# Moving VectorE's finish of the Z projection groups into the queue of rotation pieces, in an eight-core hybrid attention layer

## Chip, cores and metric

One Trainium2 chip, 8 NeuronCores, one launch. Batch b is computed by cores 2b and 2b+1, which share no data. The time is that of the slowest core in device microseconds (us); the figure of a kernel is the median of its runs.

## What is computed

The reference, cut to what matters here (4 sequences of 4096 tokens, width 2048, head dimension 128, 8 MoBA heads and 8 FoX heads):

```
h = rmsnorm(x); proj = h @ w_in            # q, k, v, z of both branches, two gates ga, gb
oa = moba_attention(rope(qa), rope(ka), va)   # top 3 past blocks of 256 keys and the own one
ob = fox_attention(qb, kb, vb, log_sigmoid(fb + b_f))
mixed = sigmoid(ga) * ((oa * silu(za)) @ w_branch_a) + sigmoid(gb) * ((ob * silu(zb)) @ w_branch_b)
x = x + mixed @ w_out
x = x + (p @ w_ple_up) * sigmoid(rmsnorm(x) @ w_ple_gate)
out = rmsnorm(x)
```

What the change touches is silu(z). With t = tanh(z/2), the kernel forms (t + 1) * z, which is 2 silu(z); the factor 2 is taken out by a column of 2.0 in V, which doubles the softmax denominator.

## The kernel before

**Work and cores.** The 32 chunks of 128 tokens are cut into nine tiles (TILES). Even cores own the first five tiles (19 chunks), odd cores the last four (13 chunks, tiles of 512, 384, 384 and 384 tokens) and also project keys and values of the first 19 chunks. A class Side (from line 33) lays the whole program of a core kind out by hand as one list of items; each engine's program walks the same list in order and issues what is its own. So the place of an item in the list is its place in every engine's queue.

**Groups.** A projection group (kind, head, tile, j) of kind K, Q, Z, G (gates), V or Kc is 16 matmuls of 128 contraction rows into one PSUM bank (line 1342; V groups line 1339). A group may be cut into parts ("U" items with lo and hi, `part`, line 232) that are laid between other work. `close_group` (line 196) runs where the last part stands. What empties the bank depends on the kind: ScalarE copies K and V, VectorE scales Q of the FoX heads (line 1820), gates get ScalarE's tanh (line 1583) and GpSimd's scaling (line 2125). **A Z group** gets ScalarE's tanh of half the group into a float32 buffer of two (line 1583, semaphore a_z), and then VectorE's finish: one scalar_tensor_tensor with the tanh buffer and the PSUM bank as inputs and ZS in bf16 as output (line 1828, semaphore v_z). v_z frees the bank for TensorE and the tanh buffer for ScalarE; GpSimd waits for it where it multiplies the attention output with ZS (line 2134).

**Rotation pieces.** K and Q groups of the MoBA heads (8 to 15) need the rotary embedding: three pieces, ("R", g, 0), ("R", g, 1) and ("R", g, 2), on VectorE (lines 1752, 1754, 1755) and a last sum on GpSimd (line 2116). `close_group` puts these pieces into a list `turning`. `turn_pieces(1)` takes one entry from its head (piece 2 goes with piece 1) and is called once in every step; without a number it empties the list. It is also emptied at once outside the windows, where a ("KB", i, 0) mark stands, and as far as needed when a bank is opened again (`open_slot`, line 175).

**Windows.** After the opening stage (norms, first projections, on odd cores all context keys) come 16 windows, one for each head: first the eight FoX heads (windows 0 to 7), then the eight MoBA heads (windows 8 to 15). A window of an odd core has 110 steps, one for each key tile and query tile. In the step of n the list has, in this order (`windows`, line 571): the scores of step n+3 ("S": TensorE line 1367; in FoX windows VectorE adds the decay row at line 1874 and ScalarE takes the exponential at line 1636; in MoBA windows ScalarE alone at line 1640), the masks of step n+2 ("M": VectorE lines 1889, 1894), one entry of `turning`, then some three matmuls of the projection work of this window, then PV of step n (TensorE line 1389). At the end of a query tile VectorE normalizes it ("O": lines 1908, 1912). Scores use banks 0 to 2, so in FoX windows the score matmul of step n waits until VectorE has done the addition of step n-3 (v_S). Projection groups take banks 5 to 7 in turn, so a bank comes back with the third group after.

**What the projection work of a window is.** Window i carries K, Q and Z of head i+1 for each tile in the order K, Q of all tiles, then Z of all tiles, then V or gate groups. So 15 windows have Z groups, four each on odd cores: 60; the four of head 0 lie ahead of the windows. In windows 7 to 14 the block means of the keys ("KB" marks: eight reductions, line 1928, and a scaling, line 1935), the block scores ("SE": TensorE line 1400) and the selection ("SV": line 1945 and after) are laid in among and behind the Z groups.

In the program before, VectorE's finish of a Z group stands at the place of the group's last part: behind S of step n+3 and ahead of PV of step n and S of step n+4.

After the windows come the branch products (line 1430), the output projection (1440), and the last gate stage (1479).

Of the kernel before, what the change touches and what calls it, by code (L numbers as in the profile page):

```python
# [12 lines left out]
ALU = mybir.AluOpType  # L13
# [27 lines left out]
class Side:  # L41
# [154 lines left out]
    def close_group(self, g):  # L196
        kind, a, t, j = g
        if kind in ("K", "Kc", "Q"):
            if a >= 8:
                r = len(self.rope)  # L200
                self.rope[g] = r
                if kind == "Kc":
                    self.n_rs = r + 1
                if g in self.tab_of:
                    x = self.tab_of[g]
                    self.tab_left[x] -= 1
                    if self.tab_left[x] == 0:
                        self.tab_end[x] = 3 * r + 3
                self.close_slot(g, "v_rp", 3 * r + 3)
                self.turning += [("R", g, 0), ("R", g, 1), ("R", g, 2)]  # L210
            else:
                self.close_slot(g, "v_ev" if kind == "Q" else "a_ev")
            if kind == "Kc":
                self.kst[g] = len(self.kst)
        elif kind == "Z":
            self.zg[g] = len(self.zg_free)
            self.z_tiles += 1
            self.zcount[g] = self.z_tiles
            self.zg_free.append(("v_z", self.z_tiles))
            self.close_slot(g, "v_z", self.z_tiles)  # L220
        elif kind == "G":
            self.zg[g] = len(self.zg_free)
            self.gates[g] = len(self.gates)
            self.zg_free.append(("p_sg", len(self.gates)))
            self.close_slot(g, "a_ev")
        else:
            if j == 0:
                self.vtile[(a, t)] = len(self.vtile)
                self.vgroup_end[a] = len(self.vtile)
            self.close_slot(g, "a_ev")  # L230
# [524 lines left out]
def build_program():  # L755
# [65 lines left out]
    ps = [es.enter_context(nc.psum_tensor("ps%d" % i, [128, 512], F32)) for i in range(8)]  # L821
# [13 lines left out]
    def sem(name):  # L835
        sems[name] = es.enter_context(nc.semaphore(name))
        return sems[name]
# [53 lines left out]
    a_z = sem("a_z")  # L891
    v_z = sem("v_z")
# [14 lines left out]
    p_gt = sem("p_gt")  # L907
# [118 lines left out]
    def local(P, t):  # L1026

        return (P.chunk(t) - P.c0) * 128
# [694 lines left out]
    def vector_program(e, P, B):  # L1723
# [34 lines left out]
        for it in P.items:  # L1758
            kind = it[0]
            if kind == "XS":  # L1760
                _k, t, k = it
                w = NORM[t][2] * 128
                for half in range(2):
                    x = 2 * k + half
# [10 lines left out]
            elif kind == "XN":  # L1775
                x = it[1]
                t, j, n = NORM[x]
                w = n * 128
                pk = ps[P.bank[it]]
# [3 lines left out]
                for c in range(NCH):  # L1783
                    e.scalar_tensor_tensor(out=B.hT[t][:, c, j * 128:j * 128 + w],  # L1784
                                           in0=B.x_quarter(x, c // 4)[:, (c % 4) * w:(c % 4 + 1) * w],
                                           scalar=gn[:, c:c + 1], in1=pk[:, 0:w], op0=ALU.mult, op1=ALU.mult).then_inc(v_xn, 1)
            elif kind == "F":
                t = it[1]
                c, n = TILES[t]
                s = P.done[it]  # L1790
                if t == 0:
# [3 lines left out]
                                in1=bfb[:].unsqueeze(1).broadcast_to([128, n, 8]), op=ALU.add).then_inc(v_ev, 1)  # L1795
            elif kind == "CC":
                s = P.done[it]
                nk = P.nk
                pk = ps[P.bank[it]]
# [4 lines left out]
                for h in range(8):  # L1804
                    e.tensor_tensor_scan(out=B.incl[:, h, 0:nk], data0=onesr[:, 0:nk], data1=tot[:, h, :], initial=zero1[:],
                                         op0=ALU.mult, op1=ALU.add).then_inc(v_cc, 1)
# [4 lines left out]
            elif kind == "U" and it[3] == NCH:  # L1811
                g = it[1]
                gk, a, t, j = g
                w = P.width(t)
                s = P.done[g]
                pk = ps[P.bank[g]]
                if gk == "Q" and a < 8:
                    q = local(P, t)
                    e.wait_ge(pe_g, s)
                    e.tensor_scalar(out=B.Q[a % 2][:, q:q + w], in0=pk[:, 0:w], scalar1=QSCALE, scalar2=None,  # L1820
                                    op0=ALU.mult).then_inc(v_ev, 1)
                elif gk == "Z":
                    q = local(P, t)
                    x = P.zg[g]
                    e.wait_ge(a_z, P.zcount[g])
                    if a >= 2:
                        e.wait_ge(p_gt, P.nt * (a - 1))
                    e.scalar_tensor_tensor(out=B.ZS[a % 2][:, q:q + w], in0=B.tz[x % 2][:, 0:w], scalar=1.0, in1=pk[:, 0:w],
                                           op0=ALU.add, op1=ALU.mult).then_inc(v_z, 1)
            elif kind == "R" and it[2] < 2:  # L1830
                rotate(it[1], it[2])
            elif kind == "R" and it[1][0] == "Kc":
                g = it[1]
                x = P.kst[g]
                w = P.width(g[2])
# [4 lines left out]
            elif kind == "TA":  # L1840
                _k, t, k = it
                w = P.width(t)
# [18 lines left out]
            elif kind == "S":  # L1861
                n = it[1]
                i, t, kt = P.steps[n]
                if i >= 8:
                    continue
                w = P.width(t)
# [9 lines left out]
            elif kind == "M":  # L1876
                n = it[1]
                i, t, kt = P.steps[n]
                a, nq = TILES[t]
                w = P.width(t)  # L1880
# [10 lines left out]
                if kt < 2 * nb and c_lo < w:  # L1891
                    x = P.piece[i, t, kt // 8]
# [3 lines left out]
            elif kind == "O":  # L1896
                o = it[1]
                i, t = P.qtiles[o]
# [10 lines left out]
                for k, (b, j0, m) in enumerate(P.obank[o]):  # L1909
# [3 lines left out]
                                    in1=B.rden[:, j0:j0 + m].unsqueeze(2).broadcast_to([128, m, 128]),  # L1913
                                    op=ALU.mult).then_inc(v_On, 1)
            elif kind == "KB":
                _k, i, k = it
# [14 lines left out]
                if k == 7:  # L1931
                    e.wait_ge(v_kb, P.n_kb * (i - 7) - 1)
                    if i > 8:
                        e.wait_ge(pe_g, P.done["SE", i - 1])
                    e.tensor_scalar(out=B.kbarb[:, 0:nb], in0=B.kb32[:, 0:nb], scalar1=1.0 / 256, scalar2=None,
                                    op0=ALU.mult).then_inc(v_kb, 1)
            elif kind == "SV":
                _k, i, k = it
                nm = P.n_masked
                if k == 0:  # L1940
                    s = P.done["SE", i]
                    e.wait_ge(pe_g, s)
                    if i > 8:
                        e.wait_ge(v_sel, 2 * (i - 8))
                    e.tensor_tensor(out=B.gsb[:, 0:nm, :], in0=ps[P.bank["SE", i]][:, 0:16 * nm].rearrange("p (m b) -> p m b", b=16),
                                    in1=past[:, 0:16 * nm].rearrange("p (m b) -> p m b", b=16), op=ALU.add).then_inc(v_gs, 1)
# [5 lines left out]
                else:  # L1952
# [3 lines left out]
                    for half in range(2):  # L1956
                        m0, m1 = P.halves[half]
                        e.tensor_tensor(out=B.selb[:, half * 128:(half + 1) * 128].rearrange("p (b m) -> p m b", m=8)[:, 0:m1 - m0, :],
                                        in0=B.gsb[:, m0:m1, :], in1=B.m8[:, m0:m1, 3:4].broadcast_to([128, m1 - m0, 16]),
# [3 lines left out]
        for n in range(16):  # L1963
            e.wait_ge(d_sgl[n % 2], 16 * (n // 2 + 1))
            for tt, t in enumerate(P.own):
                u = nt * n + tt
                w = P.width(t)
                q = local(P, t)
                for which, dst in ((1, tb), (0, ta)):
                    e.wait_ge(pe_ya, 2 * u + 2 - which)  # L1970
                    if u >= 2:
                        e.wait_ge(p_mix, u - 1)
                    e.tensor_tensor(out=dst[u % 2][:, 0:w], in0=ps[(2 * u + 1 - which) % 8][:, 0:w],  # L1973
                                    in1=sgl[n % 2][:, which, q:q + w], op=ALU.mult).then_inc(v_ta, 1)
# [76 lines left out]
        x = xt[(no - 1) % 3][:, 1536:2048]  # L2051
# [127 lines left out]
    block.tensor(by_core(tensor_program))  # L2179
    block.scalar(by_core(scalar_program))  # L2180
    block.vector(by_core(vector_program))
    block.gpsimd(by_core(gpsimd_program))
    es.close()
# [76 lines left out]
```

## Time and profile before

| what | us |
|---|---|
| median of 3 runs | 2915.08 (2913.4 to 2916.37) |
| profiled execution, its own time | 2911.76 |
| its span, slowest core (core 5) | 2910.2 |
| spans of the odd cores 1, 3, 5, 7 | 2907.4, 2909.3, 2910.2, 2908.9 |
| spans of the even cores 0, 2, 4, 6 | 2851.1, 2846.9, 2841.8, 2843.4 |
| busy on core 5: PE, VectorE, ScalarE, GpSimd | 2828.4, 1666.1, 1388.2, 477.0 |

The profile is one execution, seen on the slowest core. PE is TensorE's matmul, PEld its weight load, DVE VectorE, ACT ScalarE, POOL GpSimd. A matmul is pipelined: its reported duration has the way through the array in it, so successive matmuls overlap in the records, and a small stall can vanish under the modelled end of the matmul ahead of it. Starts of successive matmuls show it all the same. A row such as "[1.26 <-ACT arena L1583]" says that the engine was idle for 1.26 us before the instruction and that the instruction of line 1583 on ACT ended that.

### The profile page before, as it was taken

How to read it: one execution, taken by the hardware profiler on the slowest of the kernel's cores; microseconds unless marked ns; L12 is line 12 of the kernel's file. 1: busy time of each engine (PE TensorE's matmuls, PEld its weight loads, DVE VectorE, ACT ScalarE, POOL GpSimd, SP SyncE). 2: the span in 40 equal slices, each digit the busy share in tenths (PEclk: the TensorE clock that was granted, in tenths of full speed). 3: DMA queues.
4: the chain of work that ended last, by engine and by line, in shares of the span. 5: the costliest groups of instructions: out<-in, count | busy, mean ns of one | idle time of the engine just before them, and what ended most of it. 6: DMA issues, size and time to landing. Idle time of an engine off the chain costs nothing.

```text
span 2910.2 us, 64469 instructions; the slowest of 8 cores (2841.8 to 2910.2 us)
## 1 busy us (share of the span) xinstructions
PE 2828.4 (97%) x19082; PEld 1595.5 (55%) x19082; DVE 1666.1 (57%) x3370; ACT 1388.2 (48%) x2590; POOL 477.0 (16%) x593
## 2 busy tenths in 40 slices
PE   5999999999999999999999999999999999999998
PEld 2444444445666666666566666666666555544443
DVE  5745444425777667776886776687574234333333
ACT  3533210015777777777666655655666300133333
POOL 0000000000111110011221221222122133222222
PEclk9999999999999999999999999999999999999999
DMA  7474544444444544345456554665666667754332
GB/s 203 174 197 134 140 99 115 121 106 101 80 90 96 110 88 84 85 79 106 90 118 130 131 126 124 136 140 131 139 131 146 193 198 215 230 152 106 110 112 89
DMA packets 270256, 374.98 MB, mean 129 GB/s; under 512 B 97472, under 2 KB 219328, under 8 KB 261824
## 3 DMA queue, kind: packets, MB, share of 16 engines
q1 hardware_dynamic: 213520, 260.15, 30.8%
q0 software_dynamic: 26432, 94.29, 19.9%
q10 hardware_dynamic: 29968, 16.32, 2.0%
q8 instruction: 179, 2.93, 0.4%
q14 instruction: 157, 1.29, 0.2%
HBM read 380.95 MB, written 97.12 MB: 164 GB/s over the span
## 4 chain that ended last, share of the span: by engine, by line
PE 89%; DVE 4%; DMA 2%; issue 2%; ACT 1%; SPq 0%; DVEq 0%; POOL 0%; ACTq 0%; POOLq 0%
PE ps L1342 36%; PE ps L1339 15%; PE ps L1389 10%; PE ps L1367 9%; PE ps L1430 6%; PE ps L1479 6%; PE ps L1440 5%; DVE arena L1770 1%; DVE arena L1894 1%; DVE arena L1784 1%; PE ps L1489 1%; DMA arena<-MK_s 1%; DMA arena<-PG_s 1%; DMA MT_s<-arena 1%; DVE arena L1874 0%
## 5 line engine op out<-in xcount | busy, mean ns | idle before, releaser
L1342 PE MATMUL ps<-arena 128*128 128x384 bf16 (+1 forms) x6400 | 1417.7, 346 | 3.6 <-DMA arena<-w_main 3.0
L1342 PEld LDWEIGHTS ps<-arena 128*128 128x128 bf16 x6400 | 622.5, 98 | 410.7 <-issue 14.7
L1636 ACT ACTIVATE arena<-arena 128x384 bf16<-128x384 f32 (+3 forms) x880 | 534.2, 622 | 219.2 <-DVE arena L1874 183.1
L1389 PEld LDWEIGHTS ps<-arena 128*128 128x128 bf16 x5408 | 443.8, 98 | 333.2 <-issue 53.4
L1389 PE MATMUL ps<-arena 128*128 128x129 bf16 x5408 | 596.1, 221 | 19.8 <-DVE arena L1894 10.2
L1640 ACT ACTIVATE arena<-ps 128x384 bf16<-128x384 f32 (+3 forms) x880 | 438.9, 499 | 320.7 <-PE ps L1367 318.9
L1367 PE MATMUL ps<-arena 128*128 128x384 bf16 (+3 forms) x1760 | 581.4, 331 | 6.1 <-DVE arena L1874 5.5
L1874 DVE TENSOR_TENSOR arena<-ps,arena 128x384 f32<-128x384 f32 (+3 forms) x880 | 489.9, 566 | 169.0 <-PE ps L1367 161.6
L1339 PE MATMUL ps<-arena 128*128 128x512 bf16 x2048 | 495.9, 384 | 9.9 <-DMA arena<-w_v 5.4
L1894 DVE TENSOR_TENSOR arena<-arena 128x384 bf16<-128x384 bf16 (+2 forms) x832 | 363.8, 454 | 210.5 <-ACT arena L1640 195.0
L1339 PEld LDWEIGHTS ps<-arena 128*128 128x128 bf16 x2048 | 201.2, 99 | 215.2 <-issue 25.1
L1575 ACT ACTIVATE arena<-ps 128x512 bf16<-128x512 f32 x128 | 75.3, 597 | 328.5 <-PE ps L1339 328.5
L2079 POOL DMA_DIRECT2D arena<-w_main x96 | 55.0, 574 | 907.9 <-PE ps L1342 888.4
L1479 PE MATMUL ps<-arena 128*128 128x512 bf16 x832 | 188.1, 379 | 1.8 <-DMA arena<-PG_s 1.8
L1367 PEld LDWEIGHTS ps<-arena 128*128 128x128 bf16 x1760 | 172.5, 98 | 15.3 <-issue 8.7
L1430 PE MATMUL ps<-arena 128*128 128x384 bf16 (+1 forms) x1024 | 180.2, 339 | 0.0
L1669 ACT ACTIVATE arena<-arena 128x512 bf16<-128x512 f32 x52 | 32.8, 631 | 296.0 <-DVE arena L1980 295.6
L1440 PE MATMUL ps<-arena 128*128 128x512 bf16 x768 | 167.9, 379 | 0.3 <-DVE arena L1980 0.3
L1973 DVE TENSOR_TENSOR arena<-ps,arena 128x384 f32<-128x384 f32 (+1 forms) x128 | 75.7, 591 | 137.8 <-PE ps L1430 120.2
L1430 PEld LDWEIGHTS ps<-arena 128*128 128x128 bf16 x1024 | 100.2, 98 | 79.9
L2125 POOL TENSOR_SCALAR arena<-arena 128x384 bf16<-128x384 f32 (+1 forms) x128 | 68.9, 539 | 429.1 <-ACT arena L1583 413.2
L1479 PEld LDWEIGHTS ps<-arena 128*128 128x128 bf16 x832 | 81.3, 98 | 100.2 <-issue 2.4
(116 smaller groups left out, 1705.0 us busy)
## 6 DMA issues: line engine op xcount, KB each, us to landing
arena<-w_main POOLq DMA_DIRECT2D x96, 512.0 KB, 6.9
arena<-MK_s SPq DMA_DIRECT2D x80, 384.0 KB, 5.9
arena<-V_s SPq DMA_DIRECT2D x16, 1032.0 KB, 6.6
arena<-w_v POOLq DMA_DIRECT2D x32, 512.0 KB, 10.3
arena<-x_T SPq DMA_DIRECT2D x16, 1024.0 KB, 8.8
arena<-x_tok SPq DMA_DIRECT2D x13, 1024.0 KB, 5.4
arena<-x_T SPq DMA_DIRECT2D x16, 768.0 KB, 6.8
out<-arena SPq DMA_DIRECT2D x12, 1024.0 KB, 3.9
```

Source lines behind the costliest of these rows:

```text
L1339: ins = e.matmul(pk[:], lhsT=B.hT[t][:, c, j * 128:(j + 1) * 128], rhs=B.wv[:, c, :], start=(c == 0), stop=(c == NCH - 1))
L1342: ins = e.matmul(pk[:, 0:w], lhsT=B.wk[P.wk[gk, a] % 3][:, c, :], rhs=B.hT[t][:, c, :], start=(c == 0), stop=(c == NCH - 1))
L1367: e.matmul(ps[n % 3][:, c_lo:w], lhsT=B.KT[par][:, kt * 128:(kt + 1) * 128], rhs=B.Q[par][:, q + c_lo:q + w], start=True, stop=True).then_ ...
L1389: ins = e.matmul(ps[b][:, col:col + 129], lhsT=B.PT[n % 6][:, j * 128:(j + 1) * 128], rhs=B.V[par][:, kt, :], start=(kt == 0 and j == j0), ...
L1430: ins = e.matmul(ps[u % 8][:, 0:w], lhsT=wabr[x % 3][:, 8 * which + c, :], rhs=B.GTr[:, 8 * (1 - which) + c, local(P, t):local(P, t) + w], ...
L1440: ins = e.matmul(ps[b][:], lhsT=rows, rhs=WOr[:, c, b * 512:(b + 1) * 512], start=(c == 0), stop=(c == NCH - 1))
L1479: ins = e.matmul(ps[4 + 2 * (b % 2)][:], lhsT=lhs[:, c, :], rhs=PGr[:, c, b * 512:(b + 1) * 512], start=(c == 0), stop=(c == NCH - 1))
L1636: e.activation(out=B.PT[n % 6][:, c_lo:w], in_=B.Sp[n % 3][:, c_lo:w], func=AF.Exp, bias=B.ccol[:, i, kt:kt + 1], scale=1.0).then_inc(a_P, 1)
L1640: e.activation(out=B.PT[n % 6][:, c_lo:w], in_=ps[n % 3][:, c_lo:w], func=AF.Exp, scale=QSCALE).then_inc(a_P, 1)
L1874: e.tensor_tensor(out=B.Sp[n % 3][:, c_lo:w], in0=ps[n % 3][:, c_lo:w], in1=B.crow[o % 3][:, c_lo:w], op=ALU.add).then_inc(v_S, 1)
L1894: e.tensor_tensor(out=PT[:, c_lo:w], in0=PT[:, c_lo:w], in1=B.mask[x % P.mask_ring][:, (kt // 2) % 4, c_lo:w], op=ALU.min).then_inc(v_M, 1)
L1973: e.tensor_tensor(out=dst[u % 2][:, 0:w], in0=ps[(2 * u + 1 - which) % 8][:, 0:w], in1=sgl[n % 2][:, which, q:q + w], op=ALU.mult).then_in ...
```

## The change

The finish of a Z group is no longer issued where the group's last part stands. `close_group` appends an entry ("ZE", g, 0) to `turning`, and VectorE issues the same waits and the same instruction where that entry is taken out:

```diff
         elif kind == "Z":
...
             self.zg_free.append(("v_z", self.z_tiles))
             self.close_slot(g, "v_z", self.z_tiles)
+            self.turning.append(("ZE", g, 0))
...
-                elif gk == "Z":
-                    q = local(P, t)
-                    x = P.zg[g]
-                    e.wait_ge(a_z, P.zcount[g])
-                    if a >= 2:
-                        e.wait_ge(p_gt, P.nt * (a - 1))
-                    e.scalar_tensor_tensor(out=B.ZS[a % 2][:, q:q + w], in0=B.tz[x % 2][:, 0:w], scalar=1.0, in1=pk[:, 0:w],
-                                           op0=ALU.add, op1=ALU.mult).then_inc(v_z, 1)
+            elif kind == "ZE":
+                g = it[1]
+                _k, a, t, _j = g
+                w = P.width(t)
+                pk = ps[P.bank[g]]
+                q = local(P, t)
+                x = P.zg[g]
+                e.wait_ge(a_z, P.zcount[g])
+                if a >= 2:
+                    e.wait_ge(p_gt, P.nt * (a - 1))
+                e.scalar_tensor_tensor(out=B.ZS[a % 2][:, q:q + w], in0=B.tz[x % 2][:, 0:w], scalar=1.0, in1=pk[:, 0:w],
+                                       op0=ALU.add, op1=ALU.mult).then_inc(v_z, 1)
```

## Rows read from the trace of the kernel before

**Rows 1.** The page: busy time of the engines.

```profile
PE 2828.4 (97%) x19082; PEld 1595.5 (55%) x19082; DVE 1666.1 (57%) x3370; ACT 1388.2 (48%) x2590; POOL 477.0 (16%) x593
```

**Rows 2.** Spans and clock of an even and an odd core.

```profile
core 0: 2851.1 us, clock 0.992
...
core 5: 2910.2 us, clock 0.994
```

**Rows 3.** Core 5, PE's waits within 682 to 2296 us (total, times, longest).

```profile
PE ps L1389 <- DVE arena L1894: 10.2, 11, 5.6
...
PE ps L1367 <- DVE arena L1874: 5.5, 7, 1.9
```

**Rows 4.** Core 5, the Z finish of line 1828, whole span.

```profile
L1828 DVE SCALAR_TENSOR_TENSOR arena<-arena,ps x64: 546/555/689, 672.7 to 2159.0; 128x384 bf16<-128x384 f32 x48, 128x512 bf16<-128x512 f32 x16
...
  ACT arena L1583: 66.4, 54
```

**Rows 5.** Core 5, timeline of window 1 around a Z finish.

```profile
827.43 0.33 PE L1367 MATMUL ps<-arena 128*128 128x384 bf16 x1
...
827.76 0.47 ACT L1583 ACTIVATE arena<-ps 128x384 f32<-128x384 f32 x1
...
828.25 0.33 PE L1367 MATMUL ps<-arena 128*128 128x384 bf16 x1
...
828.40 0.56 DVE L1828 SCALAR_TENSOR_TENSOR arena<-arena,ps 128x384 bf16<-128x384 f32 x1 [1.34 <-ACT arena L1583]
...
828.87 2.57 DVE L1874 TENSOR_TENSOR arena<-ps,arena 128x384 f32<-128x384 f32 x5
...
829.57 0.32 PE L1367 MATMUL ps<-arena 128*128 128x384 bf16 x1 [0.33 <-DVE arena L1874]
```

**Rows 6.** Core 5, waits of PE and PEld within 822 to 841 us (window 1).

```profile
PE ps L1367 <- DVE arena L1874: 0.3, 1, 0.3
...
PEld ps L1389 <- issue: 0.7, 2, 0.4
PEld ps L1367 <- issue: 0.7, 2, 0.5
```

**Rows 7.** Core 5, waits of PE and PEld within 1429 to 1450 us (window 7).

```profile
PE ps L1367 <- DVE arena L1874: 4.1, 3, 1.9
...
PEld ps L1367 <- issue: 5.2, 6, 2.1
```

**Rows 8.** Core 5, timeline of window 7 around its third Z finish.

```profile
1440.25 0.68 DVE L1928 TENSOR_REDUCE arena<-arena 128x2 f32<-128x512 bf16 x1
1440.85 0.55 DVE L1874 TENSOR_TENSOR arena<-ps,arena 128x384 f32<-128x384 f32 x1
...
1442.66 0.56 DVE L1828 SCALAR_TENSOR_TENSOR arena<-arena,ps 128x384 bf16<-128x384 f32 x1 [1.26 <-ACT arena L1583]
1443.13 0.41 DVE L1928 TENSOR_REDUCE arena<-arena 128x1 f32<-128x256 bf16 x1
1443.65 0.18 DVE L1935 TENSOR_SCALAR arena<-arena 128x15 bf16<-128x15 f32 x1
...
1444.53 0.32 PE L1367 MATMUL ps<-arena 128*128 128x384 bf16 x1 [1.94 <-DVE arena L1874]
```

**Rows 9.** Core 5, waits of PE and PEld within 2039 to 2054 us (window 13).

```profile
PE ps L1400 <- DVE arena L1935: 0.4, 1, 0.4
PEld ps L1400 <- issue: 0.7, 1, 0.7
```

**Rows 10.** Core 5, VectorE's mask minimum of line 1894, and one beside line 2134 of POOL.

```profile
L1894 DVE TENSOR_TENSOR arena<-arena x832: 211/359/1568, 1483.3 to 2295.0; 128x384 bf16<-128x384 bf16 x126, 128x512 bf16<-128x512 bf16 x31, 128x256 bf16<-128x256 bf16 x7, 128x128 bf16<-128x128 bf16 x3
...
1543.95 1.50 DVE L1894 TENSOR_TENSOR arena<-arena 128x384 bf16<-128x384 bf16 x1
...
1544.30 0.92 POOL L2134 TENSOR_TENSOR arena<-arena 128x384 bf16<-128x384 bf16 x1
```

**Rows 11.** Core 5, VectorE's longest wait in window 15.

```profile
2269.92 0.63 DVE L1894 TENSOR_TENSOR arena<-arena 128x384 bf16<-128x384 bf16 x2 [8.75 <-DMA arena<-MK_s]
```

## Prediction

> **What bounds the kernel now.** I read the page first: TensorE is busy 2828.4 of 2910.2 us [rows 1], and no other engine reaches 60%. Then the spans: an odd core ends at 2910.2 us, an even one at 2851.1 [rows 2], and the other six pair up in the same way. So only what the change does on an odd core can move the time, and an even core would have to lose some 59 us before it counted. Third, the waits of TensorE within the 16 windows: they are short and all on VectorE, through the score matmul that waits for an addition two or three steps back (5.5 us) and through PV that waits for a mask (10.2 us) [rows 3]. The reader should see that this is the whole stock from which a change of VectorE's order can draw: tens of microseconds, not hundreds. Fourth, the instruction that is moved: 64 Z finishes, and VectorE stood idle for 66.4 us ahead of 54 of them, until ScalarE's tanh came [rows 4]. That is 1.2 us each. VectorE has idle time to spare, so the 66.4 us are not the gain. The gain is what TensorE loses through them.
>
> How it loses is in the timeline [rows 5]. The tanh starts at 827.76 and VectorE, which had nothing else that it was allowed to issue, sits idle for 1.34 us until 828.40. The score matmul of 827.43 has long been ready for its addition, but the addition stands behind the Z finish and starts at 828.87. Four more additions have piled up by then (five in 2.57 us, 0.50 apart). The starts of the score matmuls show the price: 827.43, 828.25, then 829.57 instead of 829.07. The pace of a step is 0.82 us, this one took 1.32, so 0.50 us are lost, of which the record shows 0.33 as idle.
>
> **How much TensorE loses around the Z finishes.** The profile brackets it. Idle time past the modelled end of a matmul is too little (it hides what lies under that end); the weight load's idle time is too much (a load that comes 0.2 us late can cost nothing). For the four Z groups of window 1 these are 0.3 us, and 1.4 us plus a third line of 0.2 [rows 6]; windows 0 to 6 have this pattern seven times, and sum to 1.5 and 9.6 us. Window 7, where the block-mean reductions lie among the same additions, has 4.1 us, and 5.2 on the largest line of its weight loads [rows 7], 7.3 on all four. In windows 8 to 14 the scores no longer pass VectorE; window 13 is typical with 0.4 and 0.7 us, at the block-score matmul that waits for the key means [rows 9], and the seven sum to 1.6 and 7.9. In all 7.2 and 24.8 us. Between them I counted as in the example: each distance between starts of matmuls against the undisturbed one of that width (0.163 us for 384 columns, 0.216 for 512, 0.057 for 129), summed over what follows a Z finish within 3.2 us. This gives 6.9 us for windows 0 to 6, 6.0 for window 7 and 4.1 for windows 8 to 14, 17.0 in all. I take this count, since it is the only one of the three in which nothing is hidden or counted twice.
>
> **What the change does, part by part.**
>
> *Removed:* the wait for tanh at the end of the group. Behind it on VectorE stood S of step n+4 and M of step n+3; both can now go as soon as their own inputs are there. Sixty of the 64 finishes move; the four ahead of the windows do not, since there the queue is emptied at once.
>
> *Added:* nothing is computed anew: 60 times the same instruction of 0.555 us (0.69 at 512 columns) [rows 4], the same two waits, no DMA, no semaphore. The finish now stands behind S of n+4 and M of n+3, one step later. It passes no item of SP's queue and none of GpSimd's that waits for it: line 2134 wants it a whole window later. At its new place the wait for tanh is mostly over: an addition takes 0.50 us of the 1.26 to 1.34.
>
> *Windows 0 to 6 (28 finishes).* Had the new order held in the example, the addition would start when the score is there, about 827.9, and the finish at 828.5; the first addition ends about 0.9 us earlier, the later ones still 0.4. The largest single stall of this kind is 0.5 to 0.6 us. So I let nine tenths of 6.9 go: **6.3 us**. The tenth that I keep is for finishes that meet the end of a query tile, where lines 1908 and 1912 add 0.7 to 1.0 us of VectorE work.
>
> *Window 7 (4 finishes).* Here VectorE is behind already: every step wants an addition, and every 1.1 us a reduction of 0.68 [rows 8]. TensorE then gains exactly as much idle time of VectorE as can be filled. Ahead of the third finish there are 1.26 us of idle (add 1440.85, exponential, tanh, finish 1442.66), and TensorE pays with 1.94 us [rows 8]. The last reduction (0.41), the scaling (0.18) and one addition (0.50) can now go into it: 1.1 us. The second finish can be covered by a reduction and an addition, 1.2 us. The first has only an addition, 0.5. Behind the fourth lies a single stall of 0.3 us. Sum **3.1 us**, not the 6.0 that are lost: the rest is VectorE's own work. What is late next is the addition itself.
>
> *Windows 8 to 14 (28 finishes).* Half of the 4.1 us is the block-score matmul behind the key means [rows 9]; nearly all the rest is PV behind a mask that stood behind the last Z finish. Both waits get shorter by more than they cost now. I take **3.5 us**.
>
> *What is costed at nothing.* The bank and the tanh buffer are given back some 1 to 2 us later. The bank is opened again by the third group after and the buffer by the second, and Z groups follow each other every 4 to 5 us, so some 8 us cover it. The 5.6 us that TensorE waits in window 15 for a mask load (VectorE idle for 8.75) [rows 11] have no Z finish near and stay. The even cores have 59 us of cover. After the windows nothing changes.
>
> *Sum:* 6.3 + 3.1 + 3.5 = **12.9 us**. The profiled execution took 2911.76 us and should become 2898.9; the median shown is 3.3 us above it, so the median becomes 2915.1 − 12.9 = **2902.2 us**. The ends: if only the idle time past modelled ends came back, 7.2 us; if all that the weight loads show, 24.8.
>
> *A rule weighed.* In the trace additions that stand in a row start 0.50 us apart though each is recorded with 0.555 [rows 5, 4]. The Trainium skill, "VectorE: DVE Perf Modes", section "The DRAIN you can't avoid", has it that the next operation starts only once the pipeline is empty. By that rule window 7 would fill 0.05 us more of each gap and the sum would be 13.1; the trace has the shorter distance, and the measurement decides.
>
> **The rivals.**
>
> *Nothing to measure.* The stalls go but the time is not kept: the pile of additions is as long as before, a finish later, and TensorE waits at the next score matmul; or the time won is given back at a transfer. For it: VectorE's total work is the same, and in window 7 it is the limit. Against it: outside window 7 it needs 0.50 us of each 0.82 and can catch up. If only half of the lower end were kept, 3.6 us, the median would be 2911.5.
>
> *More than forecast.* All 17.0 us go, and some stalls just outside my 3.2 us with them, up to 19: 2896. It is the upper part of the same case.
>
> *Slower.* In windows 8 to 14 the mask minimum of step n+3 moves ahead of the finish, and so may meet work of GpSimd that it missed before. Its duration is 0.36 us in the median, 1.57 at most, and 1.50 where line 2134 ran beside it [rows 10]: up to 1.2 us each. If all 28 met and all of it fell on TensorE, that would be 33.6 us; with the 9.4 of the FoX windows still won, the time would be 2939.3. It decides from (12.9 + 5.8) / 1.2, some 16 meetings more than are lost. Against it: line 2134 runs four times in a window, so moved minima meet it or leave it about equally often. The Trainium skill, "SBUF — State Buffer", section "Who interferes with whom", says that a VectorE instruction with two SBUF inputs is held for the whole of a GpSimd instruction that reads SBUF; the row of 1.50 us agrees.
>
> *The change does nothing.* The entry could be taken out in the same step as before. The list excludes it in the windows: `turn_pieces(1)` stands ahead of the step's projection work, so an entry made there waits for the next step, unless a key-mean mark or a reopened bank empties the queue.
>
> **How the numbers follow.** A measurement of this kernel can tell about 0.2%, 5.8 us, from no change. The forecast case, more than 5.8 us saved: 0.84. Nothing to measure: 0.12, most of it just short of that bound. Slower through GpSimd: 0.04; the case that nothing is moved adds nothing that I can count. The range goes from 19 us saved to 3.6 us saved, 2896 to 2911.5: it takes in the 17.0 of the whole count with a little for what lies outside it, the 7.2 of the lower end, and the upper part of the second case. The 24.8 is left out, since it counts loads that cost nothing.
>
> **What would show it.** VectorE's idle time ahead of the Z finish falls from 66.4 us to under 35, and what remains of it has no reader. In windows 0 to 6 the wait of the score matmul for line 1874 after a Z finish is gone. In window 7 the 4.1 us fall to 1 to 2 us. The wait of the block-score matmul (0.4 us in window 13) is gone. The 8.75 us in window 15 stay. It would be wrong if TensorE's starts in the windows show the same lost time at other places, or if line 1894 shows many more long ones than now.

## Result, and the profile after

The changed kernel is a little faster: the ratio to the kernel before is 0.9965, with a 95% interval of 0.9955 to 0.9975 (medians 2906.34 and 2914.11 us of 22 runs each). That is 10.2 us less, between 7.3 and 13.1; forecast were 12.9, inside that interval. Some runs of every kernel here are slow, with a granted clock well below 0.99 on one die or on both, and all ratios and all spans of timed runs are of the fast runs alone. Instructions, bytes and packets are as before; only the order on VectorE differs.

The page of the profiled execution (slowest core 1), TensorE's and VectorE's busy time and the two groups of matmuls that had waited for VectorE:

```profile
PE 2821.4 (97%) x19082; PEld 1597.3 (55%) x19082; DVE 1669.9 (57%) x3370; ACT 1385.9 (48%) x2590; POOL 476.6 (16%) x593
...
L1390 PE MATMUL ps<-arena 128*128 128x129 bf16 x5408 | 596.1, 221 | 19.3 <-DVE arena L1899 10.3
...
L1368 PE MATMUL ps<-arena 128*128 128x384 bf16 (+3 forms) x1760 | 581.4, 330 | 1.6 <-DVE arena L1879 1.5
```

VectorE's work is nearly the same as in [rows 1]. The idle time of TensorE ahead of the score matmuls fell from 5.5 us [rows 3] to 1.5 (1.5 on core 5 too); that ahead of PV did not fall. Spans of all cores, which answer to [rows 2]:

```profile
core 0: 2838.0 us, clock 0.997
core 1: 2905.7 us, clock 0.992
core 2: 2872.1 us, clock 0.989
core 3: 2904.9 us, clock 0.993
core 4: 2859.3 us, clock 0.993
core 5: 2894.0 us, clock 0.995
core 6: 2858.1 us, clock 0.991
core 7: 2900.4 us, clock 0.994
```

The odd cores agree less than before. In the two profiles they lay within 3 us and now lie within 12, and the time is the slowest one's. In the timed runs the slowest and the fastest odd core are 8.6 us apart in the mean with the change, and 5.3 to 7.6 us without it. The line of the Z finish on core 5, which answers to [rows 4]:

```profile
L1833 DVE SCALAR_TENSOR_TENSOR arena<-arena,ps x64: 544/555/689, 668.3 to 2142.1; 128x384 bf16<-128x384 f32 x48, 128x512 bf16<-128x512 f32 x16
...
  ACT arena L1584: 25.4, 43
```

The wait for the tanh is 25.4 us in 43 places, where it was 66.4 in 54. The timeline of core 5 at the same Z finish as in [rows 5]:

```profile
821.25 0.33 PE L1368 MATMUL ps<-arena 128*128 128x384 bf16 x1
...
821.47 0.47 ACT L1584 ACTIVATE arena<-ps 128x384 f32<-128x384 f32 x1
...
822.07 0.33 PE L1368 MATMUL ps<-arena 128*128 128x384 bf16 x1
822.11 0.56 DVE L1833 SCALAR_TENSOR_TENSOR arena<-arena,ps 128x384 bf16<-128x384 f32 x1 [0.83 <-ACT arena L1584]
...
822.58 1.02 DVE L1879 TENSOR_TENSOR arena<-ps,arena 128x384 f32<-128x384 f32 x2
...
822.89 0.33 PE L1368 MATMUL ps<-arena 128*128 128x384 bf16 x1
```

The wait is still 0.83 us, but two additions pile up behind it and not five, and the score matmuls keep their pace: 821.25, 822.07, 822.89. The whole stretch of the four Z groups of this window (815 to 834 us) has no wait of TensorE's matmuls or weight loads any more, where [rows 6] had 0.3 us of the first and 1.4 of the second. The third Z finish of window 7, as in [rows 8], and TensorE's waits from 1415 to 1437 us, which answer to [rows 7]:

```profile
1427.95 0.55 DVE L1879 TENSOR_TENSOR arena<-ps,arena 128x384 f32<-128x384 f32 x1
...
1428.41 0.41 DVE L1933 TENSOR_REDUCE arena<-arena 128x1 f32<-128x256 bf16 x1
...
1428.93 0.18 DVE L1940 TENSOR_SCALAR arena<-arena 128x15 bf16<-128x15 f32 x1
1429.11 0.56 DVE L1879 TENSOR_TENSOR arena<-ps,arena 128x384 f32<-128x384 f32 x1
...
1429.76 0.55 DVE L1833 SCALAR_TENSOR_TENSOR arena<-arena,ps 128x384 bf16<-128x384 f32 x1
```

```profile
PE ps L1368 <- DVE arena L1879: 1.0, 2, 0.8
PE ps L1390 <- DVE arena L1894: 1.0, 1, 1.0
```

The reduction, the scaling and an addition now fill the 1.26 us. TensorE waits 1.0 us for additions, not 4.1.

**Where the time went, by windows.** The starts of the score matmuls give the length of each window (from the first start of a window to that of the next, and in window 15 to the last start; us). The four odd cores agree within 0.2 us in nearly all of windows 0 to 7, so one core stands for them:

```
window                0     1     2     3     4     5     6     7     9    10    11    12    13    14
before, core 5     93.4  98.1 100.6 105.8  98.3  98.2 100.5 104.9  99.0 103.2 107.4  97.6 107.2  97.5
after, core 5      92.0  96.8 100.0 105.0  97.1  97.0 100.0 101.3  98.7 102.7 106.8  97.2 106.6  96.8

window 8, cores 1 3 5 7    before  99.2  99.2  99.3  99.2   after  98.4 100.9 100.1 102.4
window 15, cores 1 3 5 7   before 100.5 100.4 102.2 102.7   after 102.1 106.7 102.8 104.8
```

From the unrounded lengths, windows 0 to 6 win 6.5 us in sum on cores 1, 3 and 7 (6.6 on the last) and 7.0 on core 5. Window 7 wins 3.6 (4.6 on core 1, where it was 105.8 us long before), windows 9 to 14 win 3.1, and window 8 0.8 on core 1. That is 14.1 us where nothing comes between, 14.5 with the windows of core 5. But window 8 is longer on the other three cores, window 12 is 1.3 us longer on core 7 than on the others (a mask load again), and window 15, which has no Z finish, is longer by 2.7 us in the mean. The opening, of which the change touches nothing, took 692.4 us on core 1 and 678 to 683 on the others.

At both places TensorE waits for VectorE, and VectorE for a mask load. First VectorE on core 3 of the kernel after, in windows 8 and 15 (in the kernel before, these waits were 1.18 and 8.41 us on this core):

```profile
1548.48 0.63 DVE L1899 TENSOR_TENSOR arena<-arena 128x384 bf16<-128x384 bf16 x2 [5.57 <-DMA arena<-MK_s]
```

```profile
2262.58 0.63 DVE L1899 TENSOR_TENSOR arena<-arena 128x384 bf16<-128x384 bf16 x2 [13.00 <-DMA arena<-MK_s]
```

Then the transfers around them on this core, from GpSimd's, SyncE's and ScalarE's timelines. In window 8 there are two casts and the mask load that VectorE waits for. That load is the second of the two in the SyncE row and is issued at 1532.6. The rows after them end with the us from issue to landing:

```profile
1526.78 6.17 SPq L1173 DMA_DIRECT2D arena<-MK_s  x2
...
1532.99 0.51 POOL L2072 DMA_DIRECT2D WO_s<-w_o  x1
...
1534.37 0.55 POOL L2074 DMA_DIRECT2D PG_s<-w_pg  x1
```

```profile
WO_s<-w_o POOLq DMA_DIRECT2D x1, 512.0 KB, 11.3
PG_s<-w_pg POOLq DMA_DIRECT2D x1, 512.0 KB, 13.4
arena<-MK_s SPq DMA_DIRECT2D x1, 384.0 KB, 15.8
```

The mask load is issued 0.4 us ahead of the first cast and lands at 1548.4, 0.6 us after the second; VectorE goes on at 1548.48. In the kernel before it is issued 0.4 us behind the second cast and takes 9.8 us. In window 15 there are two loads from GT_s and, 5.3 us behind the second, the mask load:

```profile
2233.53 0.95 ACTq L1617 DMA_DIRECT2D arena<-GT_s  x2
```

```profile
2239.33 0.37 SPq L1173 DMA_DIRECT2D arena<-MK_s  x1
```

```profile
arena<-MK_s SPq DMA_DIRECT2D x1, 384.0 KB, 23.2
```

The second load from GT_s lands 0.3 us before VectorE goes on at 2262.58. The same holds wherever these loads stand at step 55: on 28 odd cores of seven profiled kernels, VectorE's wait in window 15 ends between 0.1 us before and 1.6 us after the second of them has landed.

So there were two theories to part. Theory A: TensorE gets back, window by window, what the wait for the tanh held up. Theory B: the gain is mostly that of window 7. And beside them theory C: what is missing of the gain is taken by mask loads, by the core's own transfers ahead of them (C1) or by those of the even cores, which the change shifts too (C2).

### The profile page after: what moved, and what is told of

It is laid out like the page before. It is cut to its first block, busy times and chain, and to the rows that moved or that the text cites. A ratio compares the mean times of both kernels' runs of the same rounds, so it can differ in the third digit from the quotient of the medians.

```text
span 2905.7 us, 64469 instructions; the slowest of 8 cores (2838.0 to 2905.7 us)
## 1 busy us (share of the span) xinstructions
PE 2821.4 (97%) x19082; PEld 1597.3 (55%) x19082; DVE 1669.9 (57%) x3370; ACT 1385.9 (48%) x2590; POOL 476.6 (16%) x593
## 4 chain that ended last, share of the span: by engine, by line
PE 90%; DVE 4%; DMA 3%; issue 2%; ACT 1%; SPq 0%; DVEq 0%; POOL 0%; ACTq 0%; POOLq 0%
PE ps L1343 36%; PE ps L1340 15%; PE ps L1390 10%; PE ps L1368 10%; PE ps L1431 6%; PE ps L1480 6%; PE ps L1441 5%; DVE arena L1785 1%; DVE arena L1771 1%; DVE arena L1899 1%; DMA KT_s<-arena 1%; PE ps L1490 1%; DMA arena<-MK_s 1%; DMA arena<-PG_s 1%; DMA MT_s<-arena 1%
## 5 line engine op out<-in xcount | busy, mean ns | idle before, releaser
L1343 PEld LDWEIGHTS ps<-arena 128*128 128x128 bf16 x6400 | 622.9, 98 | 409.1 <-issue 12.9
L1899 DVE TENSOR_TENSOR arena<-arena 128x384 bf16<-128x384 bf16 (+2 forms) x832 | 363.1, 452 | 219.5 <-ACT arena L1641 205.4
```

The lines of the kernel that those rows point to most:

```text
L1343: ins = e.matmul(pk[:, 0:w], lhsT=B.wk[P.wk[gk, a] % 3][:, c, :], rhs=B.hT[t][:, c, :], start=(c == 0), stop=(c == NCH - 1))
L1899: e.tensor_tensor(out=PT[:, c_lo:w], in0=PT[:, c_lo:w], in1=B.mask[x % P.mask_ring][:, (kt // 2) % 4, c_lo:w], op=ALU.min).then_inc(v_M, 1)
```

## Experiments

### The two halves

Each ratio below is to the kernel before as it ran beside that experiment on the same chip.

`fox_only` and `moba_only` queue the finishes of heads 1 to 7 or 8 to 15 alone and issue the others at once (the cut is `fox_only`; `moba_only` has `a >= 8`):

```diff
-            self.turning.append(("ZE", g, 0))
+            if a < 8:
+                self.turning.append(("ZE", g, 0))
+            else:
+                self.items.append(("ZE", g, 0))
```

> Only the finishes of heads 1 to 7 (windows 0 to 6 on an odd core) go through the queue; those of heads 8 to 15 are issued where they were. Theory A (TensorE gets back what VectorE's wait for the tanh held up, window by window): windows 0 to 6 are as short as with the whole change, 6.9 us less than before (92.0, 96.8, 100.0, 105.0, 97.1, 97.0, 100.0 us), windows 7 to 14 are as before (104.9, 99.2, 99.0, 103.2, 107.4, 97.6, 107.2, 97.5). The median is some 6 us below before if nothing is given back. Theory B (most of the saving is in window 7, where VectorE is the limit, and what is won in windows 0 to 6 is given back by window 7): window 7 gets longer than 104.9 by several us, and the median is within 2 us of before.

Ratio 0.9974 (0.9950 to 0.9998), 7.6 us. Windows 0 to 6 are as with the whole change to 0.1 us on every odd core, windows 7, 9 to 11, 13 and 14 as before. Theory B falls: window 7 stays at 104.8 to 104.9 on three cores (105.7 on one, a length that one core of the kernel before has too). Window 8 has 99.5 to 100.9 us, where it should have been 99.2: the wait at three quarters of the window ("step 0.75") is here, and makes it 1.7 us longer on core 7, though the half that shortens window 8 is not. That part of theory C was wrong.

> Only the finishes of heads 8 to 15 (windows 7 to 14 on an odd core) go through the queue. Theory A: windows 0 to 6 as before (93.2 to 105.7 us), window 7 101.3 instead of 104.9, windows 9 to 14 each 0.3 to 0.7 us shorter, 3.0 in sum; the median some 5 to 7 us below before, less what windows 8 and 15 give back. If the gains of the two halves are independent, fox_only and moba_only add up to the whole change (10.2 us). Theory C (give-back at mask loads): the stall at step 0.75 of window 8, absent before and 1.7 to 2.5 us on three of four odd cores with the whole change, is there with this half alone, since it is this half that takes the 0.58 us stall at step 0.62 of window 8 away; in fox_only it is absent.

Ratio 0.9963 (0.9942 to 0.9983), 10.8 us. Windows 7 to 14 are those of the whole change, window 7 at 101.2 to 101.3, and window 8 is 98.3 to 98.4 on all four cores: VectorE still waits there, up to 2.4 us, but TensorE loses nothing by it. Window 15 has 100.0 to 101.8 us, no longer than before. VectorE's waits that are put down to mask loads on core 3, fox_only and then moba_only:

```profile
DVE arena L1902 <- DMA arena<-MK_s: 16.1, 3, 8.3
```

```profile
DVE arena L1902 <- DMA arena<-MK_s: 8.3, 1, 8.3
```

What differs in window 8 is when the awaited mask load is issued and lands, counted from the start of the window. In fox_only it is issued at 63.4 us, just behind the second cast (63.0), and lands at 75.4 to 76.8. In moba_only it is issued at 61.0, ahead of the first cast (61.4), and lands at 72.9 to 73.7, together with the second. With the whole change it is issued at 61.0 too, but the second cast and the mask load land later, at 73.4 to 76.8.

By the ratios the halves add to 18.4 us and together give 10 or 11, but each of these figures is uncertain by 3 to 9 us. The median of the spans of all four odd cores over the timed runs is steadier than the slowest core. It is 2907.1 us before, 2902.2 in fox_only, 2897.5 in moba_only and 2895.3 with the whole change (`after_again`, below): the halves add to 14.5, and together they give 11.8. In the window lengths they do add (6.5 and 7.7, against 14.1). The 2.7 us between the spans may be the mask loads of windows 8 and 15, or chance.

### Is there room at the new place?

`double_finish` issues each Z finish twice:

```diff
+                e.scalar_tensor_tensor(out=B.ZS[a % 2][:, q:q + w], in0=B.tz[x % 2][:, 0:w], scalar=1.0, in1=pk[:, 0:w],
+                                       op0=ALU.add, op1=ALU.mult).then_inc(v_zd, 1)
+                e.wait_ge(v_zd, P.zcount[g])
                 e.scalar_tensor_tensor(out=B.ZS[a % 2][:, q:q + w], in0=B.tz[x % 2][:, 0:w], scalar=1.0, in1=pk[:, 0:w],
```

> The whole change, with each Z finish issued twice (same inputs, same output, the second waits for the first): 64 times 0.55 to 0.7 us more of VectorE work at the new place. Theory A says that VectorE has room for it everywhere but in window 7: windows 0 to 6 lose at most 1 us each against the changed kernel (together 1 to 4), window 7 gets longer by about three times 0.6 = 1.8 us (from 101.3 to about 103), windows 9 to 14 by 0.2 each. Rival: the new place is itself tight, and the second finish is lost almost whole in each FoX window, 4 times 0.6 us, 2.4 us a window; then windows 0 to 6 are longer than before the change.

Ratio 1.0001 (0.9971 to 1.0032): the whole gain is gone. Windows 0 to 6 are 93.7, 98.3, 100.7, 105.8, 98.7, 98.4 and 100.7 us, 8.5 more than with the change and 2 more than before it; window 7 is 104.0, 2.7 more; windows 9 to 14 are 6.7 more in sum, and window 8 is 100.4 to 101.1. Theory A had allowed 1 to 4 us for windows 0 to 6 and 0.2 for each of windows 9 to 14, so its picture of a VectorE with room was wrong by a factor of two to eight in the first and of five in the second. The second finish starts 0.66 us after the first (0.79 at 512 columns), of which 0.10 is its wait for the first. It costs TensorE 0.3 us in a FoX window (8.5 / 28) and as much in windows 9 to 14, not nothing and not the whole of the rival; in window 7 it costs all of it (2.7, for 3 times 0.66 and once 0.79). TensorE's waits in the windows, core 5:

```profile
PE ps L1391 <- DVE arena L1903: 13.2, 17, 6.0
...
PE ps L1369 <- DVE arena L1883: 5.5, 13, 1.4
PE ps L1402 <- DVE arena L1944: 3.0, 4, 0.9
```

The second line is the one that the change had brought from 5.5 to 1.5. So the score matmuls stand near an edge: VectorE may be late by about one instruction, and of each further one about half comes through.

`after_again` is the changed kernel once more, beside the others.

> The changed kernel once more, as the yardstick on this chip. Ratio 0.9965 within 0.001. Windows 0 to 6 at the same lengths to 0.2 us. What differs between its odd cores should be the opening, window 8 (98.4 to 102.4 us) and window 15 (102.1 to 106.7), and nothing else.

Ratio 0.9961 (0.9931 to 0.9991), as expected. The lengths of windows 0 to 7, 9 to 11, 13 and 14 repeat to 0.1 us. Window 8 has 99.6, 99.8, 98.3 and 99.9, window 15 99.9, 103.8, 100.4 and 103.4. So window 8 is again longer than 98.4 on three cores, but window 15 is only 0.4 us longer than before in the mean, not 2.7. The opening is 688.2 us on core 5 and 679 to 680 on the others: the late core is another one than in the first profile, at a wait for the same step of the opening (it ends at 221 us, and at 226 in the first profile).

### Whose transfers delay the mask loads?

`odd_only` queues on odd cores only:

```diff
-            self.turning.append(("ZE", g, 0))
+            if self.odd:
+                self.turning.append(("ZE", g, 0))
+            else:
+                self.items.append(("ZE", g, 0))
```

> The changed order on odd cores alone; even cores issue each Z finish where it was. Theory C2 (the new stall in window 8 and the longer one in window 15 of the odd cores come from transfers of the even cores, which the change shifts): the stall at step 0.75 of window 8 is absent on all four odd cores, window 8 is 98.4 us, and the even cores lose their added stalls near 1470, 1700 and 1945 us, with windows of 1763 to 1769 us in sum. Rival C1 (the odd core runs into its own transfers because it comes earlier): stalls of 1.7 to 2.5 us in window 8 on most odd cores, as with the whole change. Windows 0 to 7 and 9 to 14 of the odd cores are the same in both, 14 us less than before.

Ratio 0.9968 (0.9955 to 0.9981). Window 8 has 99.7, 102.6, 99.3 and 99.8 us, the wait is on all four odd cores, and window 15 has 102.5 to 105.8. C2 as it was put falls: the even cores are in their old order and the waits stay. That the even cores' transfers have no part in them is not shown. The even cores' spans are 2861.2 to 2865.1 us, longer than before (2841.8 to 2851.1) though nothing in them was changed, with waits near 1470 and 1947 us that the kernel before does not have or has smaller. In the timed runs on this chip the median even span is 2861.6 us against 2855.3, so 6 us is the safer figure. With only the odd cores changed, their neighbours got longer, and have the slack to bear it.

`before_gl_late` and `after_gl_late` move the two GT_s loads of odd cores to step 106 of window 15, `cast8_early` moves also two casts:

```diff
-                if i == 15 and k == per // 2:
+                if i == 15 and k == (per - 4 if self.odd else per // 2):
                     add(("GL", 0))
...
-                if k in cast_at:
+                if k in cast_at and not (self.odd and i == 8 and k in cast_at[2:4]):
                     add(("CAST", i, cast_at.index(k)))
+                if self.odd and i == 6 and k in (48, 54):
+                    add(("CAST", 8, 2 + (k == 54)))
```

> The kernel before, with one edit on odd cores: the two loads of 1664 KB from GT_s (GL 0 and 1) are issued at step 106 of window 15 instead of step 55. Theory C (the wait at step 0.75 of window 15 is a mask load queued behind these loads): the stall of 4.7 to 6.4 us there is gone, window 15 falls from 100.5 to 102.7 us to 94 to 96 (half-speed clock after it included), and the median falls by 5 to 8 us. Rival: the mask load is late by its own place behind the gate stores in SyncE's queue; then the stall stays above 3 us.

Ratio 0.9993 (0.9982 to 1.0004). The mechanism is as expected: window 15 is 93.6 to 93.7 us on all four cores, and the wait of 4.7 to 6.4 us is gone. The median hardly moves (2 us, not clear of no change): the part behind the windows takes 620.2 to 624.2 us where it took 614.5 to 616.2. TensorE now waits at the first branch product, which needs what is loaded from GT_s (core 5):

```profile
2329.45 2.92 PE L1430 MATMUL ps<-arena 128*128 128x512 bf16 x8 [4.30 <-ACT arena L1583]
```

The name in the brackets is the last semaphore that the trace has; the tanh was long done. What ends the wait is the loads: the third and the fourth load from GT_s are issued 1.0 and 2.6 us after the second has landed, and the fourth lands 0.4 us before this start. A wait that was removed at one place was paid at the next that needed the same data.

> The changed kernel with the same edit. Theory C: window 15 at 94 to 96 us on every odd core, so that what the change wins is not given back there; against before_gl_late the gain is then near the full 14 us of windows 0 to 14 less the new stalls of window 8 (0 to 2.5 us): 11 to 14 us, where the change alone showed 10. Median 2895 to 2900. Rival (what is given back is in the opening and in window 8): the difference between the two late kernels stays at 8 to 10 us.

Ratio 0.9931 (0.9907 to 0.9955). Window 15 is 93.7 us on all four, window 8 has 98.4, 100.3, 98.4 and 99.8. Against before_gl_late that is 0.9938, 18 us, and not the 8 to 10 of the rival. It rests on three runs and is uncertain by 8 us, so it does not contradict the expected 11 to 14 (spans of the odd cores in the profiles: 2885.6 to 2897.8 against 2906.6 to 2913.0).

> after_gl_late with a further edit on odd cores: the two 1 MB casts (w_o and w_pg of chunk 8) that stand at steps 62 and 70 of window 8 are issued in window 6, steps 48 and 54. Theory C1 (the window 8 stall is a mask load behind these two casts): window 8 is 98.4 us or less on all odd cores and no wait for the mask load is left there. Rival C2: the stall stays on two or three of the four cores. Median the same as after_gl_late within 2 us.

Ratio 0.9945 (0.9925 to 0.9965). That is 4 us above after_gl_late in the ratio, within the uncertainty of both; the median odd span is the same (2887.4 and 2887.0). Window 8 is 98.3 to 98.4 us on all four odd cores, for the first time with the queued FoX finishes. The mask load, issued at the same 61.0 us of the window, now lands at 67.6 to 68.7. C1 holds there: what delays the mask load is the core's own two casts, though in this order they are issued just behind it and not ahead. The stage behind the windows takes 615.5 to 616.3 us here and hardly pays for the late loads any more, the first two of which have landed at 108.7 to 110.3 us after the start of window 15 and not at 111.7 to 114.4 as in before_gl_late. Why they land sooner was not tried. Window 15 is 93.7 us on three cores and 95.2 on one, where VectorE waits 4.5 us for another mask load.

### The change with both places cleared

`before_moved` and `after_moved` have the GT_s loads at step 88, behind the last mask load of the window, and the two casts in window 6, as in cast8_early:

```diff
-                if i == 15 and k == per // 2:
+                if i == 15 and k == (88 if self.odd else per // 2):
                     add(("GL", 0))
```

> The kernel before with two edits on odd cores: the GT_s loads of window 15 at step 88 instead of 55 (behind the last mask load of that window, and 15 us earlier than in the late version, whose stage after the windows paid 6 to 9 us), and the two casts of chunk 8 in window 6 instead of window 8. Expected: window 15 at 94 to 96 us, the stage after the windows at 614 to 617 us, windows 0 to 14 as before; median 5 to 7 us below before. If the loads at step 88 still arrive late for the branch products, the tail stays at 618 or more and the median is as before.

Ratio 0.9978 (0.9963 to 0.9993), 6.4 us. Window 15 is 93.6 to 93.7, the part behind the windows 614.6 to 616.3. Window 8 is 98.7 to 98.8, 0.5 less than before: the awaited mask load takes 5.2 to 6.3 us to land there, and took 9.8 to 10.8. Smaller waits came up in windows 10 and 12 on three cores (1.8 to 2 us), and two openings were late (687.5, 689.5).

> The changed kernel with the same two edits. Theory C1 (what the change wins in windows 0 to 14, 14.3 us, arrives in the time only if the two places that wait for mask loads do not take it): windows 8 and 15 at 98.4 and 94 to 96 us, span of the odd cores 2883 to 2888 where the opening is undisturbed, and against before_moved a gain of 13 to 15 us (0.45% to 0.5%) instead of the 10 us (0.35%) of the change alone. Rival (the missing 4 us are in the opening or in the stage after the windows): the gain over before_moved is again 10 us or less.

Ratio 0.9915 (0.9896 to 0.9935), 24.8 us from four runs, the fastest kernel of the study. The spans of its odd cores:

```profile
core 1: 2889.9 us, clock 0.995
...
core 3: 2892.3 us, clock 0.994
...
core 5: 2887.4 us, clock 0.996
...
core 7: 2884.7 us, clock 0.995
```

Window 8 is 98.4 on all four, window 15 93.7 to 94.2, windows 0 to 7 as with the change alone. Against before_moved the ratio is 0.9915 / 0.9978 = 0.9937 (0.9912 to 0.9962 from the two intervals), 18 us; the median odd span of the timed runs goes from 2901.4 to 2887.0 us, by 14.4, which is the 14.1 to 14.5 of the windows. With nothing cleared the same figure moved by 11.8 us (after_again) and 13.0 (odd_only). So with the two places cleared the whole gain arrives on the median odd core; the 18 us of the time, uncertain by 7, agree with it but could not show it alone.

## Why the prediction was right, and where it was not

*That only odd cores count:* right. On even cores the change made spans longer by up to 25 us between the two profiles (by 4.5 us in the median of the timed runs, after_again against before), unseen in the time. The rows of the kernel before could not show that they would.

*How much TensorE loses, counted from starts:* right. The count of 6.9 us for windows 0 to 6 was made on core 5 and came back whole there (7.0); the other three got 6.5 to 6.6, and I had let 6.3 go. The two brackets, idle time past the modelled end and idle time of the weight load, were 7.2 and 24.8 us; 14.1 came back. The lower one should have been 6.8: for windows 8 to 14 the profile's waits of TensorE sum to 1.2 us and not to 1.6. Only the slow end of the range, half of that bracket, rests on it, and would move by 0.2 us.

*Window 7, where VectorE is the limit:* the mechanism was right, the sum was 3.1 and measured 3.6. Of the 6.0 us lost, 2.4 stayed, since they are VectorE's own work. double_finish shows the same from the other side: each finish more costs its full time there.

*Windows 8 to 14:* 3.5 forecast, 4.0 measured on core 1, where no new wait comes in. The wait of the block-score matmul [rows 9] is gone.

*"VectorE can catch up outside window 7":* the step that was too easy. One finish one step later fits; two do not (0.3 us lost for each added one, in windows 9 to 14 as well). The prediction had reasoned from VectorE's share of a step, 0.50 of 0.82 us, and not from how late an addition may come; that one instruction was just what the slack held was luck.

*"The 8.75 us in window 15 stay":* this step failed. VectorE's wait there [rows 11], 7.7 to 9.4 us on the four odd cores before, became 9.2 to 13.0 in the first profile of the changed kernel and 7.8 to 11.7 in the second; window 15 grew by 2.7 and 0.4 us in the mean. In window 8 VectorE's wait for a mask load, 1.2 to 2.1 us before, became 4.3 to 5.6 on three cores, and the window was 1.2 to 4.0 us longer than the 98.4 of the fourth. I had taken waits for transfers as fixed because nothing near them was edited. The runs showed that they move with the transfers' timing, and that taking the core's own large transfers away from the mask loads (cast8_early, after_moved) removes them.

*The sum:* 12.9 us lies within the measured 7.3 to 13.1, so the time alone does not say that it is off. The windows do: what was forecast at 12.9 gave 14.1, and what was put at nothing took some 1 to 3 us back. That the two errors have opposite signs, and so bring the median odd span to 11.8 and 13.0, is luck. The rest of the distance to 10.2 is in the slowest of four cores, where one late opening hides part of the gain, and in the noise. The rival of a gain given back at a transfer named this mechanism, but at a size that did not come.

*The rule weighed:* the Trainium skill, "VectorE: DVE Perf Modes", section "The DRAIN you can't avoid", also says that a next operation that is not held starts earlier. So the 0.50 us between additions of 0.555 us are no disagreement with that section, and its rule gives no 13.1.

*The slower rival:* no sign of it. Line 1899 has 363.1 us in all (core 1), as against 363.8 before (core 5), and of its instructions on core 5 78 are longer than 0.9 us, as against 81 before; the moved mask minima meet GpSimd no more often. The Trainium skill, "SBUF — State Buffer", section "Who interferes with whom", has such an instruction held while GpSimd reads SBUF; the 1.50 us of [rows 10] agree with it, and what matters here is how often they meet.

*The last test named in the prediction:* VectorE's idle time ahead of the finish fell below 35 (25.4), the 4.1 us of window 7 to 1.0, both as written.

*What stays open.* Why the same casts and GT_s loads take longer to land with the whole change than in moba_only (second cast at 73.4 to 76.2 us of window 8, against 72.6 to 73.5). The position of the neighbouring even core was not tried apart from odd_only, and it may matter for how long the transfers take. Why an opening is late was not tried either: five of the 48 profiled odd cores, in four of the twelve kernels, have one of 687 to 692 us where the others have 676 to 685, also with the kernel before's order (before_moved). As the slowest core sets the time, it hides part of a gain.

## What to carry to other kernels

An in-order engine that waits for another engine's short result should be given the instructions behind it first, when they are ready earlier; the price of not doing so is read from the distances between starts on the bound engine, not from the waiting engine's idle time (66.4 us waited, 14.1 lost). A stage that gets faster meets its transfers earlier: list the waits for transfers in the stages behind, and ask what large transfers of the same core are under way with each, whether issued ahead of it or just behind. And when the slowest of several equal cores sets the time, look at every core, since a gain common to all can be eaten on one.

## What was not expected of the hardware

The lengths of the windows repeat to 0.1 us between cores and runs wherever no transfer is waited for, so effects of half a microsecond can be read from single profiles that the time (here known to 3 us at best) can't show. Where a mask load is waited for they do not: window 15 of the changed kernel has 99.9 to 106.7 us in eight cores of two profiles.

A wait for transfers costs more than itself: behind 5.7 us of waiting in window 15 the granted clock was 0.50 for 6.8 us (core 5 before), and with the wait gone (before_gl_late) window 15 went from 102.2 to 93.7 us, 8.5 us less.

A mask load of 384 KB that was issued 0.4 us ahead of two casts still landed only with them, after 15.8 us; without the casts the same load took 6.6 us (core 3, after and cast8_early).

With only the odd cores' order changed, the unchanged even cores got longer: 2861.6 us in the median of the timed runs of odd_only, against 2855.3 of the kernel before beside it. By what way the runs do not say.
